# A retention branch's gate products moved into the last two heads of a delta net, with the reading of x joined to the retention stage

## What was changed

1. The delta net keeps its filler in heads 6 and 7: the eight gate tiles of the retention branch, whose tanh is kept in `mT`. The merge begins with the eight projection tiles of that branch, multiplied with `mT`, and goes on with ssd and gdn as before; it has 40 tiles.
2. The reading stage and the retention stage are one stage without a barrier between. The small columns are computed with split operands instead of plain float32, and the first retention products stand before and after the cumulative sums of the decays.
3. The high part of x lies where x itself lay (`xres`), so the copy of it at the start of the delta net (`x_moved`) is gone, and x is read from memory again, 2 MB, in the stage of the dense output.

```diff
-        xres = sb("xres", [P, NT, D])
+        xwhole, xhi = pair(ctx, "xres", [P, KT, S])
...
+        gat_g = Products(2, lambda j, i: gate_cols(2, i * 4 + j), 2, 2)
+        prj_g = Products(2, lambda j, i: w_cols(projs[2], (i * 4 + j) * P, P), 2, 2)
...
 # reading and retention, TensorE
+                        for k in range(KT):
+                            nc.tensor.matmul(psum[1][:, n * 64:(n + 1) * 64], xsplit[:, k, n * P:(n + 1) * P], wsp[:, k, :], ...)
+                            ins = nc.tensor.matmul(psum[1][:, n * 64:n * 64 + 32], xlo[:, k, n * P:(n + 1) * P], wsp[:, k, 0:32], ...)
+                    ins.then_inc(s_sm, 1)
+                    g.pair_tokens3(pe, 0, 0, 0, hi6[:, 0:2], xsplit, xlo)
+                    pe.wait_ge(s_cum, 1)
...
+                        nc.tensor.matmul(psum[3][:, n * 24:(n + 1) * 24], cst[:, K_U:K_U + P], la[:, n, :], start=True, stop=True)
...
+                    g.pair_tokens3(pe, 0, 1, 0, hi6[:, 0:2], xsplit, xlo)
+                    pe.wait_ge(s_a, 7)
                     in_turns(pe, RH, body)
...
 # delta net, TensorE and ScalarE
-                        fill = filler(h + 2) if gemm else (lambda n: None)
+                        fill = filler(h + 2)
...
+                    def taken(j, i):
+                        if i < GH:
+                            tap(j, i)
+                        else:
+                            gat_g.wait_ready(act, j, i - GH)
+                            nc.scalar.activation(mT[:, (i - GH) * 4 + j, :], psum[j % 2][:, :], ACT.Tanh, scale=0.5).then_inc(g_free[j % 2], 1)
...
-                    for k in range(KT):
-                        nc.scalar.activation(xhi[:, k, :], xsplit[:, k, :], ACT.Copy).then_inc(q_["x_moved"], 1)
...
 # merge
+            parts = [(prj_g, 2, 2), (mrg_g[1], 1, MT), (mrg_g[0], 0, MT)]
...
+                                if at == 0:
+                                    g.wait_ready(dve, j, i)
+                                    tile = mT[:, ds(i * 4 + j, 1), :].rearrange("p a c -> p (a c)")
+                                    nc.vector.scalar_tensor_tensor(out=tile, in0=tile, scalar=1.0, in1=psum[j % 2][:, :], op0=ALU.add, op1=ALU.mult).then_inc(g_free[j % 2], 1)
...
 # dense output
+                        if split_x:
+                            act.wait_ge(x_back, 16 * NT)
...
             load_wide(sp_, t["mix_w_out"][0], 1)
+            for n in range(NT):
+                sp_.dma_start(xres[:, n, :], t["x"][0, n * P:(n + 1) * P, :]).then_inc(x_back, 16)
             load_rows(sp_, t["ln_mix_g"], t["ln_mix_b"])
```

More of the change, by code:

```diff
@@ L292, in program @@
+        mrg_g = {b: Products(2, lambda j, i, b=b: w_cols(projs[b], i * 256 + (j // 2) * P, P) if j % 2 else gate_cols(b, i * 2 + j // 2), KT // 2, 2) for b in (1, 0)}
         xw = [t["xa_w_q"][0], t["xa_w_k"][0], t["xa_w_v"][0]]
         xa_g = Products(3, lambda j, i: w_cols(xw[j // 2], i * 256 + (j % 2) * P, P), XH, 3, (4, 5))
[L295 to L352, removed]
[L353 to L425 removed]
@@ L450, in program, with quarter @@
             g = ret_g
+            x_tok = yT[:, 1].rearrange("p k s -> p (k s)").rearrange("p (n d) -> p n d", n=NT)
+            quarters = [(2 * n + a, n, a) for n in range(NT) for a in range(2)]
+            x_bank = psum[2:8]
+            def quarter(ap, n, a):
+                return ap[:, 4 * a:4 * a + 4, n * P:(n + 1) * P]
+            wsm = b2("wsm", [P, KT, 32])
+            wsp = b2("wsp", [P, KT, 64], f32r)
+            sm, bsm = b2("sm", [P, 12, NT, 24]), b2("bsm", [P, 2, NT, 8])
+            smlo, small = b2("smlo", [P, NT, 32]), b2("small", [P, NT, 32])
+            nea = b2("nea", [P, 24])
+            s_x, s_cst, s_par, s_par2 = [sem(f"x_in{n}") for n in range(NT)], sem("cst_in"), sem("par_in"), sem("conv_in")
+            s_wsm, s_wsh, s_wsl = sem("small_columns_in"), sem("small_columns_hi"), sem("small_columns_lo")
+            s_xt, s_sm, s_sml, s_xhi, s_xlo = sem("xT_psum"), sem("small_psum"), sem("small_lo"), sem("x_hi"), sem("x_lo")
+            s_v, s_a, s_cum, s_half = sem("in_dve"), sem("in_act"), sem("cum_psum"), sem("half_set")
+            cum_ps = psum[3][:, 0:96].rearrange("p (n c) -> p n c", n=NT)
+            tot_ps = psum[4][:, 0:96].rearrange("p (n c) -> p n c", n=NT)
             with nc.Block() as block:
@@ L454, in _ @@
                 def _(sp_):
+                    sp_.dma_start(cst[:, 0:P], t["consts"][:, 0:P]).then_inc(s_cst, 16)
+                    for n in range(NT):
+                        sp_.dma_start(x_tok[:, n, :], t["x"][0, n * P:(n + 1) * P, :]).then_inc(s_x[n], 16)
+                    sp_.dma_start(wsm[:, :, 0:8], w_cols(w_in, C_GA, 8)).then_inc(s_wsm, 16)
+                    sp_.dma_start(wsm[:, :, 8:24], w_cols(w_in, C_SDT, 16)).then_inc(s_wsm, 16)
+                    sp_.dma_start(wsm[:, :, 24:32], w_cols(w_in, C_GB, 8)).then_inc(s_wsm, 16)
+                    for j in range(2):
+                        g.load_first(sp_, j)
+                    sp_.dma_start(par[:, :], t["par_rows"]).then_inc(s_par, 16)
+                    sp_.dma_start(cst[:, P:K_END], t["consts"][:, P:K_END]).then_inc(s_par, 16)
+                    for j in range(2, 6):
+                        g.load_first(sp_, j)
+                    sp_.dma_start(cw_g[:, :, :], t["conv_g"]).then_inc(s_par2, 16)
+                    sp_.dma_start(cw_s[:, :, :], t["conv_s"]).then_inc(s_par2, 16)
+                    sp_.dma_start(cb_s[:, :], t["convb_s"]).then_inc(s_par2, 16)
+                    sp_.dma_start(nw_g[:, :], t["norm_g"]).then_inc(s_par2, 16)
+                    sp_.dma_start(nw_s[:, :], t["norm_s"]).then_inc(s_par2, 16)
                     sp_.wait_ge(zero_set, 1)
@@ L510, in body @@
                             ins.then_inc(q_["oT_psum"], 1)
-                    for half in range(2):
-                        g.pair_tokens3(pe, 0, half, 0, hi6[:, 0:2], xsplit, xlo)
+                    pe.wait_ge(s_cst, 16)
+                    for u, n, a in quarters:
+                        pe.wait_ge(s_x[n], 16)
+                        if u >= 6:
+                            pe.wait_ge(s_xlo, u - 5)
+                        for k in range(4):
+                            ins = nc.tensor.transpose(x_bank[u % 6][:, k * P:(k + 1) * P], x_tok[:, n, (4 * a + k) * P:(4 * a + k + 1) * P], ident)
+                        ins.then_inc(s_xt, 1)
+                    pe.wait_ge(s_wsl, 1)
+                    for n in range(NT):
+                        pe.wait_ge(s_xlo, 2 * n + 2)
+                        for k in range(KT):
+                            nc.tensor.matmul(psum[1][:, n * 64:(n + 1) * 64], xsplit[:, k, n * P:(n + 1) * P], wsp[:, k, :], start=(k == 0), stop=False,
+                                             skip_group_check=True)
+                            ins = nc.tensor.matmul(psum[1][:, n * 64:n * 64 + 32], xlo[:, k, n * P:(n + 1) * P], wsp[:, k, 0:32], start=False, stop=(k == KT - 1),
+                                                   skip_group_check=True)
+                    ins.then_inc(s_sm, 1)
+                    g.pair_tokens3(pe, 0, 0, 0, hi6[:, 0:2], xsplit, xlo)
+                    pe.wait_ge(s_cum, 1)
+                    for n in range(NT):
+                        nc.tensor.matmul(psum[3][:, n * 24:(n + 1) * 24], cst[:, K_U:K_U + P], la[:, n, :], start=True, stop=True)
+                        ins = nc.tensor.matmul(psum[4][:, n * 24:(n + 1) * 24], cst[:, K_ONE:K_ONE + P], la[:, n, :], start=True, stop=True)
+                    ins.then_inc(s_sm, 1)
+                    g.pair_tokens3(pe, 0, 1, 0, hi6[:, 0:2], xsplit, xlo)
+                    pe.wait_ge(s_a, 7)
                     in_turns(pe, RH, body)
@@ L538, in body, with small_hi @@
                                 g.split_hi(act, j, i + 1, hi)
-                    for j in range(6):
-                        g.split_hi(act, j, 0, hi)
+                    def small_hi():
+                        act.wait_ge(s_wsm, 16 * 3)
+                        nc.scalar.activation(wsp[:, :, 0:32], wsm[:, :, :], ACT.Copy).then_inc(s_wsh, 1)
+                    for u, n, a in quarters:
+                        act.wait_ge(s_xt, u + 1)
+                        nc.scalar.activation(quarter(xsplit, n, a), v3(x_bank[u % 6][:, :]), ACT.Copy).then_inc(s_xhi, 1)
+                        if u == 5:
+                            small_hi()
+                    for j in range(2):
+                        g.split_hi(act, j, 0, hi)
+                    act.wait_ge(s_sm, 1)
+                    nc.scalar.activation(smlo[:, :, :], psum[1][:, 0:256].rearrange("p (n c) -> p n c", n=NT)[:, :, 32:64], ACT.Copy).then_inc(s_sml, 1)
+                    act.wait_ge(s_v, 4)
+                    nc.scalar.activation(sm[:, 3], sm[:, 2], ACT.Exp).then_inc(s_a, 1)
+                    nc.scalar.activation(bsm[:, 1], bsm[:, 0], ACT.Exp).then_inc(s_a, 1)
+                    nc.scalar.activation(nea[:, :], par[:, 0:24], ACT.Exp).then_inc(s_a, 1)
+                    act.wait_ge(s_v, 5)
```

(159 more changed lines are left out.)

84 lines of the change are left out of this document (31 added, 53 removed).

## The program it belongs to

```python
def hybrid_mixer(x, w_in, ...):
    (gdn_qkv, gdn_z, gdn_a, gdn_b, ssd_xbc, ssd_z, ssd_dt,
     ret_q, ret_k, ret_v, ret_g, gate_logits) = split_columns(x @ w_in)
    y_gdn = gated_deltanet_branch(gdn_qkv, gdn_z, gdn_a, gdn_b, ...)     # 8 heads
    y_ssd = ssd_branch(ssd_xbc, ssd_z, ssd_dt, ...)
    y_ret = retention_branch(ret_q, ret_k, ret_v, ret_g, cos, sin)
    gates = jax.nn.sigmoid(gate_logits).reshape(bsz, seq, N_BRANCH, D_MODEL)
    merged = (gates[:, :, 0] * (y_gdn @ w_proj_gdn)
              + gates[:, :, 1] * (y_ssd @ w_proj_ssd)
              + gates[:, :, 2] * (y_ret @ w_proj_ret))
    return merged @ w_out
...
x = layer_norm(DN_ALPHA * x + mix, ln_mix_g[l], ln_mix_b[l])
```

## Where the time went without the edit

| | before |
|---|---|
| median of 3 runs | 1772.84 us (1772.53 to 1773.41) |
| the profiled execution | 1773.65 us |
| its span | 1771.8 us |
| mean granted TensorE clock | 0.927 |
| TensorE matmul busy | 1573.3 us, 89% of the span |
| VectorE busy | 1015.2 us, 57% |
| ScalarE busy | 699.8 us, 39% |
| GpSimd busy | 303.9 us, 17% |
| input tiles of 128x512 on xhi and ring_lo, matmuls | 960, 347.9 us |

### Profiler output for the unedited kernel

The page is one execution under the profiler, slowest core; times in us unless marked ns, Lnnn a source line. Parts: engine busy times, 40 slices in busy tenths (PEclk is TensorE's granted clock), DMA queues, the critical chain, the costliest instruction groups (busy, mean ns, idle before and its releaser), DMA issues. The chain is left out here.

```text
span 1771.8 us, 25965 instructions
## 1 busy us (share of the span) xinstructions
PE 1573.3 (89%) x9748; PEld 1317.1 (74%) x9748; DVE 1015.2 (57%) x1491; ACT 699.8 (39%) x1227; POOL 303.9 (17%) x244
## 2 busy tenths in 40 slices
PE   4999889996999999976999999879988489999980
PEld 4999778886777777765888888668867468888860
DVE  4343357775566666653433433653255379999976
ACT  3222134333444444442322222333350067777751
POOL 2133115441244444420000000000000000000002
PEclk6999989998999999985999999989999589999995
DMA  6422212220211111100433333343300969999933
GB/s 175 130 71 71 72 48 72 59 70 14 71 49 49 48 49 49 49 25 10 122 95 95 95 95 95 131 144 94 95 2 27 341 230 397 399 401 400 399 130 142
DMA packets 219152, 226.47 MB, mean 128 GB/s; under 512 B 9536, under 2 KB 165312, under 8 KB 218944
## 3 DMA queue, kind: packets, MB, share of 16 engines
q1 hardware_dynamic: 215616, 212.79, 36.7%
q0 software_dynamic: 3456, 12.58, 1.9%
HBM read 209.11 MB, written 16.25 MB: 127 GB/s over the span
## 5 line engine op out<-in xcount | busy, mean ns | idle before, releaser
L257 PE MATMUL bank<-xhi,ring_lo 128*128 128x512 f32 x960 | 347.9, 410 | 8.9 <-DVE ring_lo L245 8.9
L257 PEld LDWEIGHTS bank<-xhi,ring_lo 128*128 128x128 f32 x960 | 183.1, 191 | 48.8 <-DVE ring_lo L245 9.7
L257 PE MATMUL bank<-xT_lo,ring_lo 128*128 128x512 f32 x448 | 177.6, 396 | 0.0
L257 PE MATMUL bank<-yT_lo,ring_lo 128*128 128x512 f32 (+1 forms) x448 | 170.1, 380 | 0.0
L272 PE MATMUL bank<-ring_lo,yT_lo 128*128 128x256 f32 x448 | 126.9, 283 | 0.0
L245 DVE TENSOR_TENSOR ring_lo<-ring,ring_lo 128x1024 fp32r<-128x1024 f32 x52 | 64.0, 1233 | 106.7 <-ACT ring_lo L240 106.2
L257 PE MATMUL bank<-m_yhi,ring_lo 128*128 128x512 f32 x384 | 122.6, 390 | 0.0
L240 ACT ACTIVATE ring_lo<-ring 128x1024 fp32r<-128x1024 f32 x80 | 84.2, 1055 | 91.0 <-PE bank L257 86.7
L257 PEld LDWEIGHTS bank<-yT_lo,ring_lo 128*128 128x128 f32 x448 | 85.0, 190 | 16.8
L257 PEld LDWEIGHTS bank<-xT_lo,ring_lo 128*128 128x128 f32 x448 | 85.8, 191 | 12.3
L272 PEld LDWEIGHTS bank<-ring_lo,yT_lo 128*128 128x128 f32 x448 | 85.7, 191 | 0.3
(11 more groups left out here) (436 smaller groups left out, 3831.4 us busy)
## 6 DMA issues: line engine op xcount, KB each, us to landing
ring<-in_mix_w_in SPq DMA_DIRECT2D x104, 512.0 KB, 3.9
yT<-in_moe_w_gate SPq DMA_DIRECT2D x8, 2048.0 KB, 12.6
yT<-in_moe_w_up SPq DMA_DIRECT2D x8, 2048.0 KB, 13.8
yT<-in_moe_w_down SPq DMA_DIRECT2D x8, 2048.0 KB, 12.5
w<-in_moe_w_gate SPq DMA_DIRECT2D x8, 2048.0 KB, 14.0
w<-in_moe_w_up SPq DMA_DIRECT2D x8, 2048.0 KB, 13.9
w<-in_moe_w_down SPq DMA_DIRECT2D x8, 2048.0 KB, 12.4
expert_rows<-e_ye SPq DMA_DIRECT2D x16, 512.0 KB, 9.9
```

The source lines that it names most:

```text
L257: ins = nc.tensor.matmul(psum[j % 2][:, 0:cols], a, b[:, k, :], start=(k + m == 0), stop=(k == KT - 1 and m == 2))
```

## Timing with the edit

Run time went down by 2.6%.

| | before | changed |
|---|---|---|
| median | 1773.12 us (1772.53 to 1774.94, 4 runs) | 1726.81 us (1724.78 to 1727.31, 4 runs) |
| ratio to before | | 0.9735, 95% interval 0.9718 to 0.9752 |
| the profiled execution, its span | 1773.65 us, 1771.8 us | 1726.58 us, 1724.6 us |
| mean granted TensorE clock | 0.927 | 0.944 |

The kernel became 2.65% faster, 46.3 us by the medians and 47.2 us by the two spans. This is the first part of the page of the changed kernel: busy time, share of the span, instructions.

What follows compares the result with a forecast made beforehand. TensorE was taken to set the time, without gaps in the merge and filled heads, through small-step chains elsewhere. Terms -43.6 + 6 - 11 + 1.5 - 0.5, with 0.5 us for the read, rounded to -47: 1726 us, between 1714 and 1737.

Steps and rivals of the forecast that it cites:

- the merge and the two heads: Merge loses eight tiles, 192 matmuls at 0.227 us, 43.6 us less; delta net heads 6 and 7 take 6 us more.
- the granted clock of both last heads: In delta net heads 6 and 7, chains of small steps set the time, at a granted TensorE clock of 0.50.
- gaps and clock together: In heads 6 and 7, filler fills the chain's gaps and lifts the clock to 1.00; most of its work is free.
- Head 7's length: Last delta net head, which prepares no next head: estimated at 39 us with filler.
- the chain of the decays: At the start, it stays and still stands ahead of the second half of the first retention product.
- the missing copy of x: At the delta net's start, a gain of perhaps 0.5 us.
- The join at the start: First retention product's first half slips under the decays, barrier and splits leave the path: 11 us less.
- The merge's start: The merge's first product also waits for a split of y: about 1.5 us more.
- The second read of x: Lands beside the dense output's splits, loads done early enough: nothing, or up to 2 us; 0.5 us counted.

## Afterwards

### Why the prediction was right in its sum, and wrong in two of its terms

The forecast was 1726 us, the measured time 1726.8. The mechanism of the large terms, the merge and the two heads, was right; the closeness of the sum is luck, because a term that was about 4 us too small and a drift of 3.6 us in the other direction cancel. One reading was off too: the prediction put the granted clock of both last heads at 0.50, and head 6 was at 0.88.

**The main cause: eight gate tiles moved from a place where TensorE had no gap to one where it had many.** The merge ran without gaps, so the prediction counted 192 matmuls at 0.227 us, 43.6 us, as saved. The merge became 43.4 us shorter. That match has a share of luck as well: with the buffers as in the changed kernel and all 48 tiles in it, the merge took 272.4 us and not 270.1, so the eight tiles weigh 45.8 us and the merge's slower pace gave 2.4 us back. The two last heads of the delta net waited on chains of small steps, and took 5.8 us more with all of that work in them (82.7 against 76.9); the prediction said 6. Undone alone, with everything else of the change kept, this move costs 34 us: that kernel took 1760.8 us, 0.9924 of the kernel before, where the whole change takes 0.9735. Joining the first two stages is the rest. Each undone alone, the two parts cost 34.0 and 20.7 us, 8.4 more than the 46.3 us of the whole; some 5 us of that are the second kernel's median above its own trace (20.7 against 15.4 by the spans), which no trace explains, and 2.4 us are the merge's pace.

**Why the moved work was nearly free.** The prediction named gaps and clock together. A kernel with all gate tiles in the merge, and with a third of the filler's matmuls in the two heads, their results unused, separates them. Its 64 matmuls (14.5 us at 0.227) lift the granted clock of head 7 from 0.50 to 1.00, and the two heads become 8.7 us shorter (75.9 to 67.2 us): the clock is worth at least that. From there, the full filler adds another 128 matmuls, 29.1 us, and 15.5 us of time, at the same clock. So 13.6 us of that were taken in by gaps alone, at the full clock: TensorE's idle time in the two heads went from 7.7 to 0.4 us, and its busy time grew by 22.9 us for 29.1 us of matmuls, so the small dependent matmuls also left room in time that the trace counts as busy. The two heads differ. With the filler's move alone undone, head 6 was at 0.97, so the gaps did the work there: it grows from 35.2 to 44.0 us with the filler, for 21.8 us of matmuls (96 at 0.227). In head 7 the clock paid for the rest: with all of its filler it took 38.7 us, without any 40.7.

**Head 7's length** was an estimate, 39 us with the filler; it took 38.7, with head 6 at 44.0 as predicted.

**The step that failed: the chain of the decays, and with it the size of the gain at the start.** The prediction kept the chain at the length it had, 11.4 us, placed it ahead of the second half of the first retention product, and counted 11 us for joining the two stages, with 0.5 us for the missing copy of x. The end of head 5 came 15.4 us earlier. The chain is not 11.4 us long by itself. Before, GpSimd computed the low part of x at just that time (22.4 to 32.3 us), and VectorE's small instructions took 1.2 us each instead of 0.2. The change gave that subtraction to VectorE ahead of the chain. The chain then takes 5.6 us and is over before TensorE needs its result. With GpSimd's eight subtractions put back beside the chain, their results unused, the chain took 11.7 us, TensorE waited 4.5 us, and the kernel took 1732.2 us, 5.4 us more. Part of the price is the granted clock behind the wait, 0.50 for 9 us more. With the chain that long, head 5 ended 10.0 us earlier than in the kernel before, where the prediction had counted 11.5; with the short chain it was 15.4. So the short chain accounts for the whole 3.9 us of the miss and more, and the 11.5 us that the prediction counted beside it were 1.5 us too many. These are single traces: the small columns ahead of the chain alone ended 2.6 us apart in the changed kernel and in this one. The chain's price could have been read from the trace of the kernel before: 128x96 elements take 0.26 us at 33.0 us and 1.2 us at 28.7 us, in the same chain.

The Trainium skill's page "SBUF — State Buffer", section "Who interferes with whom", says that a VectorE instruction with two inputs in SBUF (the on-chip memory of the tiles), or in its two-port mode, and a GpSimd instruction that reads SBUF exclude one another for a whole instruction. The traces agree in the main: the slow small instructions last about as long as one of GpSimd's (9.85 us for eight, 1.23 us each), those behind GpSimd's last take 0.26 us again, and the one with an input in PSUM (where the matmuls write) took 0.25 us. But with the subtractions put back, an addition with both inputs in SBUF also took 0.25 us, at 23.7 us, where GpSimd's first subtraction had just ended by an estimate (the eight, evenly long, took 10.07 us from 22.44 on).

**The join at the start** is worth 15 to 16 us by the traces: head 5 ends 15.4 us earlier than before, and with the reading stage apart again, head 7 ends 16.1 us later. By the medians that kernel is 20.7 us slower than the changed one. The missing copy of x, for which the prediction gave half a microsecond, gave nothing: the delta net's first matmul came 4.66 us after the last one ahead of it before, and comes 5.05 us after it in the changed kernel, or 4.66 us in two of the other kernels without the copy.

**The merge's start** cost 1.9 us (1.5 predicted), since its first tile waits for the second weight's split and the split of y, and a gate tile waited for neither. **The second read of x** cost at most 0.5 us in the dense output (63.74 against 63.28; 0.5 predicted): ScalarE waited 0.84 us for it, beside TensorE's products.

**What the prediction left out:** from the attention stage to the end, code that the change does not touch took 600.8 us instead of 597.2. In the traces of the four other kernels built from the changed one the same stretch took between 598.4 and 601.6 us, with no order that follows what each of them does. I take it as scatter between executions and programs, but haven't shown where it comes from: all five share the new places of the buffers, and all five lie above the kernel before, so a cost of these places isn't ruled out.

### What to carry to other kernels

Independent matmuls are worth moving from a stage where TensorE never waits into one where it waits on short chains, and the price is read from the windows of the stretch that is to take them: its idle time and its granted clock, head by head, as here one head had gaps at nearly the full clock and the next had both gaps and the low clock. A wait of TensorE has to be priced with the clock that follows it: 4.5 us of standing still brought 4.2 us more behind it, at 0.50. Where a chain of small VectorE instructions lies on the path, look at their durations one by one against what GpSimd does at that moment; the same shape at 0.2 and 1.2 us in one chain is a cost that moves with the schedule and isn't part of the chain. A sum that comes out right has to be checked term by term, because two terms can cancel.

### What the runs showed of the hardware that was not expected

- The small instructions of VectorE, 96 elements in each partition, were held up to nearly sixfold (0.21 to 1.2 us) by GpSimd subtractions of 128x512, which themselves went on at 1.23 to 1.26 us each. The reciprocal of the same shape took 0.75 us with and without them.
- A pair of tiles of the merge took 10.99 us before and 11.09 us in the changed kernel, and the same 11.09 us in the kernel with the gate tiles back in the merge, whose merge is the same as before's but whose buffers lie elsewhere. Over the 48 tiles that is 2.4 us (270.07 and 272.43 from first matmul to the next stage's first split). ScalarE's readings of the gate tiles show it in the timelines, before and then the kernel with the gates back in the merge:

```profile
937.01 0.60 ACT L1553 ACTIVATE m_gt<-bank 128x512 f32<-128x512 f32 x1 [3.91 <-PE bank L257]
947.99 0.60 ACT L1553 ACTIVATE m_gt<-bank 128x512 f32<-128x512 f32 x1 [4.43 <-PE bank L257]
```

```profile
932.51 0.60 ACT L1567 ACTIVATE m_gt<-bank 128x512 f32<-128x512 f32 x1 [4.50 <-PE bank L258]
943.59 0.60 ACT L1567 ACTIVATE m_gt<-bank 128x512 f32<-128x512 f32 x1 [3.98 <-PE bank L258]
```

  The granted clock was 1.00 in both. Whether the place of an operand in memory does this was not tried on its own.
- A third of the filler was enough to hold the granted clock at 1.00 through head 7, where TensorE was idle for 4.5 of 31.8 us; without it the clock was at 0.50 with 11.1 us idle in 40.7.
- The same small columns, in kernels whose code is the same up to there, ended up to 3 us apart: the granted clock fell from 1.00 to 0.50 at 13.5 us in one trace and at 16.0 us in another, and the first retention product began at 25.2 and at 22.1 us. So two traces of kernels that share this beginning can differ by 3 us before any edit acts.
